# Last drain of the merging projection and the feed-forward norm placed behind the second weight split

**Trace summary.** How to read it: one execution, slowest core, us unless ns; L and a number is a source line. 1 busy time by engine, 2 the same in 40 slices (tenths; PEclk the granted TensorE clock), 3 DMA queues, 4 the chain that set the end, 5 groups by cost and what they waited for, 6 DMA issues and landing times.

```text
span 2734.8 us, 30664 instructions
## 1 busy us (share of the span) xinstructions
PE 2591.3 (95%) x11981; PEld 2147.4 (79%) x11981; DVE 1637.2 (60%) x1806; ACT 1212.2 (44%) x1630; POOL 10.8 (0%) x62
## 2 busy tenths in 40 slices
PE   1599879799999999999999999999999999999999
PEld 1477767688888888888888888888888888888887
DVE  6889687577554555556555675556555554455554
ACT  1345544444433444444444665454444344344443
POOL 0000000000000000000000000000000000000000
PEclk9999999899999999999999999999999999999999
DMA  9898558477655556555554584445555555555554
GB/s 382 304 346 319 179 201 295 177 261 278 225 188 197 185 186 200 197 185 185 185 185 157 162 270 140 137 143 190 177 185 184 199 186 198 188 187 196 187 197 139
DMA packets 254815, 566.08 MB, mean 207 GB/s; under 512 B 9967, under 2 KB 25068, under 8 KB 242156
## 3 DMA queue, kind: packets, MB, share of 16 engines
q1 hardware_dynamic: 252164, 562.87, 60.1%
q10 hardware_dynamic: 2538, 1.65, 0.2%
HBM read 562.39 MB, written 2.10 MB: 206 GB/s over the span
## 4 chain that ended last, share of the span: by engine, by line
PE 87%; DVE 7%; DMA 4%; issue 1%; ACT 1%; ACTq 0%; DVEq 0%
PE acc L470 80%; DVE acc_ada L1545 3%; PE tp L494 3%; DMA w_raw<-in_w_ada_dram 2%; DVE w_lo L429 2%; DMA w_raw<-in_w_in_dram 1%; PE sc L2977 1%; ACT w_hi L424 0%; PE sc L3069 0%; PE sc L3068 0%; PE sc L3085 0%; PE sc L2605 0%; PE tp L2700 0%; DMA rowsA<-in_g_norm_mix_dram 0%; PE tp L2790 0%
## 5 line engine op out<-in xcount | busy, mean ns | idle before, releaser
L429 DVE TENSOR_TENSOR w_lo<-w_raw,w_hi 128x1024 fp32r<-128x1024 f32 (+2 forms) x878 | 1053.4, 1217 | 582.3 <-ACT w_hi L424 574.2
L424 ACT ACTIVATE w_hi<-w_raw 128x1024 fp32r<-128x1024 f32 (+2 forms) x878 | 912.4, 1054 | 875.4 <-PE acc L470 783.7
L470 PE MATMUL acc<-w_hi,h_hi 128*128 128x512 f32 (+2 forms) x2272 | 713.9, 395 | 8.8 <-DVE h_lo L1630 4.4
L470 PE MATMUL acc<-w_lo,h_hi 128*128 128x512 f32 (+2 forms) x2272 | 700.6, 390 | 0.0
L470 PE MATMUL acc<-w_hi,h_lo 128*128 128x512 f32 (+2 forms) x2272 | 699.5, 389 | 0.0
L470 PEld LDWEIGHTS acc<-w_lo,h_hi 128*128 128x128 f32 x2272 | 428.0, 189 | 88.9
L470 PEld LDWEIGHTS acc<-w_hi,h_lo 128*128 128x128 f32 x2272 | 428.1, 189 | 88.6
L470 PEld LDWEIGHTS acc<-w_hi,h_hi 128*128 128x128 f32 x2272 | 417.6, 189 | 92.7 <-issue 7.2
L470 PE MATMUL acc<-w_hi,f_hi 128*128 128x512 f32 x864 | 268.7, 392 | 0.0
L470 PE MATMUL acc<-w_hi,f_lo 128*128 128x512 f32 x864 | 266.1, 389 | 0.0
L470 PE MATMUL acc<-w_lo,f_hi 128*128 128x512 f32 x864 | 266.0, 389 | 0.0
(11 more groups left out here) (423 smaller groups left out, 1686.6 us busy)
## 6 DMA issues: line engine op xcount, KB each, us to landing
w_raw<-in_w_ff_dram SPq DMA_DIRECT2D x128, 1024.0 KB, 5.2
w_raw<-in_w_in_dram SPq DMA_DIRECT2D x108, 1024.0 KB, 4.9
w_raw<-in_w_ada_dram SPq DMA_DIRECT2D x96, 1024.0 KB, 6.7
w_raw<-in_w_ffn_gate_dram SPq DMA_DIRECT2D x44, 1024.0 KB, 5.0
w_raw<-in_w_ffn_up_dram SPq DMA_DIRECT2D x44, 1024.0 KB, 5.0
w_raw<-in_w_ffn_down_dram SPq DMA_DIRECT2D x44, 1024.0 KB, 5.0
w_raw<-in_w_out_dram SPq DMA_DIRECT2D x32, 1024.0 KB, 5.1
w_raw<-in_w_up_fox_dram SPq DMA_DIRECT2D x8, 1024.0 KB, 5.0
```

Source lines behind the costliest of these rows:

```text
L424: nc.scalar.activation(dst, src, ACT.Copy).then_inc(hi_done, 1)
L429: nc.vector.tensor_tensor(dst, src, hi.bitcast(F32), ALU.subtract).then_inc(lo_done, 1)
L470: last = nc.tensor.matmul(acc[b][:, t, 0:width], st[:, kt, t * P:(t + 1) * P], w[:, slot, kt - 2 * j, 0:width], start=(kt == 0 and n == 0) ...
```

**Starting point.**

| | us |
|---|---|
| median of 3 runs | 2731.72 (2730.73 to 2732.98) |
| profiled execution, its own time | 2736.53 |
| span of the profile | 2734.8 |
| PE busy | 2591.3 (95%) |
| DVE busy | 1637.2 (60%) |
| ACT busy | 1212.2 (44%) |
| chain that ended last | PE 87%, DVE 7%, DMA 4%, issue 1%, ACT 1% |

**Reference program.**

```python
# D_MODEL = 2048, SEQ = 256, D_FF = 8192
mod = silu_c @ w_ada[l] + b_ada[l]
shift_m, scale_m, gate_m, shift_f, scale_f, gate_f = jnp.split(mod, N_MOD, axis=-1)
...
mix = jnp.concatenate([o_diff, o_mla], axis=-1) @ w_out[l]      # merging projection
x = x + gate_m[:, None, :] * mix

h = modulate(rmsnorm(x, g_norm_ffn[l]), shift_f, scale_f)       # feed-forward norm
f = jnp.square(jax.nn.relu(h @ w_ff1[l])) @ w_ff2[l]
x = x + gate_f[:, None, :] * f
```

**Modification.** On ScalarE and VectorE, the drain of the last `w_out` chunk, its squares and the feed-forward norm no longer stand before and behind four splits of `w_ff1`: splits 0 and 1 of `w_ff1` come first, then drain, squares and norm, then the pieces of h, one behind each further split. ScalarE evaluates a Sqrt on one column of `ident` behind split 0. In the first chunk of the first part, the two macs go behind splits 5 and 7 instead of 1 and 5. TensorE transposes three pieces ahead instead of two. `norm_scale` stands between the variance and the reciprocal.

```diff
@@ -432,31 +432,31 @@
             return (w_hi[:, h.slot(RING), 0:k, 0:width], w_lo[:, h.slot(RING), 0:k, 0:width],
                     raw[:, L.slot(RING), 2 * j:2 * j + k, 0:width])
 
-        def mac_after(nk, macs):
+        def mac_after(nk, macs, at_end=False):
 
             nl = -(-nk // 4)
-            return {0: (), 1: (0,), 2: (0, nl // 2)}[macs]
-
-        def load_of(nk, macs, j):
-
-            return j // 2 + sum(1 for q in mac_after(nk, macs) if q < j // 2)
-
-        def act_halves(act, nk, width, h, L, after=None, macs=0):
+            return (nl - 2, nl - 1) if at_end else {0: (), 1: (0,), 2: (0, nl // 2)}[macs]
+
+        def load_of(j, where):
+
+            return j // 2 + sum(1 for q in where if q < j // 2)
+
+        def act_halves(act, nk, width, h, L, after=None, where=()):
             for j in range(-(-nk // 2)):
-                Lj = L + load_of(nk, macs, j)
+                Lj = L + load_of(j, where)
                 hi, lo, src = half_places(h + j, Lj, j % 2, min(2, nk - 2 * j), width)
                 split_hi(act, h + j, Lj, j % 2, hi, src)
                 if after:
                     after(j)
 
-        def dve_halves(dve, nk, width, h, L, after=None, macs=0, mac=None):
+        def dve_halves(dve, nk, width, h, L, after=None, where=(), mac=None):
             nh = -(-nk // 2)
             for j in range(nh):
-                Lj = L + load_of(nk, macs, j)
+                Lj = L + load_of(j, where)
                 hi, lo, src = half_places(h + j, Lj, j % 2, min(2, nk - 2 * j), width)
                 split_lo(dve, h + j, lo, src, hi)
-                if (j % 2 == 1 or j == nh - 1) and j // 2 in mac_after(nk, macs):
-                    mac(mac_after(nk, macs).index(j // 2), Lj + 1)
+                if (j % 2 == 1 or j == nh - 1) and j // 2 in where:
+                    mac(where.index(j // 2), Lj + 1)
                 if after:
                     after(j)
 
@@ -525,12 +525,12 @@
                     n.load += 1
                     macs_so_far += 1
 
-            def weights(w, chunks, nk, row0=0, col0=0, uniform=None, widths={}, macs=0):
+            def weights(w, chunks, nk, row0=0, col0=0, uniform=None, widths={}, macs=0, macs_at_end=False):
                 nonlocal macs_so_far
                 nh, nl = -(-nk // 2), -(-nk // 4) + macs
-                where = mac_after(nk, macs)
 
                 def chunk(c):
+                    where = mac_after(nk, macs, macs_at_end and c.known() and c.k == 0)
                     def between(q, L):
                         if q in where:
                             ada(c.times(macs, macs_so_far) + where.index(q), L)
@@ -573,7 +573,7 @@
             weights(A["w_out"][0], 4, KD, macs=2)
             gate_bias(GATE_F, 2)
             for part in range(2):
-                weights(A["w_ff1"][0], 8, KD, col0=part * HALF1, macs=0 if part else 2)
+                weights(A["w_ff1"][0], 8, KD, col0=part * HALF1, macs=0 if part else 2, macs_at_end=part == 0)
                 weights(A["w_ff2"][0], 4, HALF1 // P, row0=part * HALF1)
             assert macs_so_far == 6 * KD
             w2 = A["w_in_2"][0]
@@ -744,6 +744,23 @@
                 act.wait_ge(S(tag + "_rstd"), 1)
                 scaled(tag, range(2))
 
+            def norm_under(tag, squares, made, piece):
+
+                def after(j):
+                    if j == 0:
+                        nc.scalar.activation(sc[0][:, 0:1], ident[:, 0:1], ACT.Sqrt)
+                    elif j == 1:
+                        squares()
+                        norm(tag)
+                        act.wait_ge(S("mod_made"), made)
+                        piece(0)
+                        piece(1)
+                    else:
+                        piece(j)
+                        if j == 2:
+                            scaled(tag, range(2, 4))
+                return after
+
             def modulated(tag, first_use, scale, shift):
 
                 def piece(p):
@@ -781,7 +798,7 @@
                 return after
 
             def weights(chunks, nk, drain, uniform=None, widths={}, first=None, late=None, macs=0, leave_last=False,
-                        during={}):
+                        during={}, macs_at_end=False):
 
 
                 nh, nl = -(-nk // 2), -(-nk // 4) + macs
@@ -798,7 +815,8 @@
                         if c.known() and c.k in during:
                             during[c.k](j)
                     act_halves(act, nk, widths.get(c.k, CW) if c.known() else CW, c.times(nh, n.half),
-                               c.times(nl, n.load), after, macs)
+                               c.times(nl, n.load), after,
+                               mac_after(nk, macs, macs_at_end and c.known() and c.k == 0))
 
                 chunk_loop(act, chunks, chunks if uniform is None else uniform, chunk)
                 if not leave_last:
@@ -1046,7 +1064,7 @@
                 chunk_squares("ff", c.k)
 
             weights(4, KD, lambda c: None, late=squares_of_x1, uniform=0, macs=2,
-                    first=split)
+                    first=split, leave_last=True)
             use += 1
 
             def relu_drain(c):
@@ -1066,10 +1084,10 @@
 
             for part in range(2):
                 ff_use, ff_half, ff_acc = use + 8 * (part == 0), n.half, n.acc
-                weights(8, KD, relu_drain, late=f_hi_out, macs=0 if part else 2, leave_last=True, first=first_chunk(
-                    lambda: (act.wait_ge(S("mod_made"), 3), norm("ff")),
-                    modulated("ff", use, gmod[:, KD:2 * KD], modT[:, 3 * KD:4 * KD]),
-                    lambda: scaled("ff", range(2, 4))) if part == 0 else None)
+                weights(8, KD, relu_drain, late=f_hi_out, macs=0 if part else 2, leave_last=True, macs_at_end=part == 0,
+                        first=norm_under("ff", lambda: squares_of_x1(At(3)), 3,
+                                         modulated("ff", use, gmod[:, KD:2 * KD], modT[:, 3 * KD:4 * KD]))
+                        if part == 0 else None)
                 use = ff_use + 16
 
                 def during_ff2(j):
@@ -1510,14 +1528,29 @@
                     V.tensor_scalar(xs[:, 1, cols], x[:, 1, cols], stat[:, 7:8], None, ALU.mult).then_inc(
                         S(tag + "_xs1"), 1)
 
-            def norm(tag):
+            def norm(tag, between=None):
                 dve.wait_ge(S(tag + "_sumsq"), 4)
                 token_sums(stat[:, 0:2], 0)
                 V.tensor_scalar(stat[:, 2:4], stat[:, 0:2], 1.0 / D, EPS, ALU.mult, ALU.add).then_inc(S(tag + "_var"), 1)
+                if between:
+                    between()
                 dve.wait_ge(S(tag + "_std"), 1)
                 link(V.reciprocal(stat[:, 6:8], stat[:, 4:6]))
                 dve.sem_inc(S(tag + "_rstd"), 1)
                 scaled(tag, range(2))
+
+            def norm_under(tag, drain, scale, piece):
+
+                def after(j):
+                    if j == 1:
+                        drain()
+                        norm(tag, scale)
+                        scaled(tag, range(2, 4))
+                        piece(0)
+                        piece(1)
+                    elif j > 1:
+                        piece(j)
+                return after
 
 
             bank, free = tp_wait(dve, At(0))
@@ -1676,7 +1709,9 @@
                         if c.known() and c.k in during:
                             during[c.k](j)
                     dve_halves(dve, nk, widths.get(c.k, CW) if c.known() else CW, c.times(nh, n.half),
-                               c.times(nl, n.load), after, macs, lambda o, L: mac(c.times(macs, macs_so_far) + o, L))
+                               c.times(nl, n.load), after,
+                               mac_after(nk, macs, macs_at_end and c.known() and c.k == 0),
+                               lambda o, L: mac(c.times(macs, macs_so_far) + o, L))
 
                 chunk_loop(dve, chunks, chunks if uniform is None else uniform, chunk)
                 if not leave_last:
@@ -1966,11 +2001,15 @@
                     o1_piece(j + 3)
 
 
-            weights(4, KD, add_gated(KD, S("x1_ready"), gate_m), macs=2, first=split)
-            mod_column(4, use)
+            x1_drain = add_gated(KD, S("x1_ready"), gate_m)
+            weights(4, KD, x1_drain, macs=2, first=split, leave_last=True)
+            scale_use = use
             use += 1
-            norm_scale(1, 4 * KD, vecB[:, 0:KD])
             ffc = 0
+
+            def last_x1():
+                x1_drain(At(3))
+                mod_column(4, scale_use)
 
             def square_drain(c):
                 a = c + ff_acc
@@ -1987,9 +2026,10 @@
 
             for part in range(2):
                 ff_use, ff_acc = use + 8 * (part == 0), n.acc
-                during_ff1 = (first_chunk(lambda: norm("ff"), modulated("ff", use), lambda: scaled("ff", range(2, 4))) if part == 0 else
-                              lambda j: x_drain(At(3)) if j == 1 else None)
```

(25 more changed lines are left out.)

**Outcome.** New time over old: 0.9956, so close to no change.

| | before | after |
|---|---|---|
| median, us (9 runs each) | 2735.57 (2730.13 to 2737.68) | 2722.39 (2717.59 to 2726.37) |
| ratio, 95% interval | | 0.9956 (0.9945 to 0.9967) |
| span of the profile, us | 2734.8 | 2722.5 |

A forecast was written before the change was run, and what follows sets the result against it. The prediction took TensorE to bound the kernel, though it idles 11.13 us at this boundary. Its terms, 9.1 + 3.8 + 0.4 = 13.3 us won, gave 2718.4 us, with a range from 2715.0 to 2723.5 us.

The forecast's parts named there:

- The first matmul 9.1 us earlier: At the boundary ahead of w_ff1: transposes start near 511.0 instead of 520.15, and from there to first matmul stays 3.4 us.
- The second stall goes, 3.8 us: In the first w_ff1 chunk: 1.9 us of TensorE idling behind a mac and 1.9 us of slow matmuls go.
- One group of transposes moves into the wait, 0.4 us: On TensorE, one group of transposes moves into the wait ahead of the first w_ff1 chunk, winning 0.4 us.
- The first 12 matmuls stay slow, 5.18 us: Start of w_ff1: 5.18 us at granted clock 0.50, since column sums and a shorter wait still stand ahead.
- The way in which it could have ended slower: First w_ff1 chunk: small waits hold the clock at 0.50 through eight halves, 46 us instead of 31, about 2737 us; slower 0.02.
- Nothing downstream gives it back: Behind the boundary: the time won is kept, as TensorE is the limit there; no size given.

**Why the prediction was right or wrong.**

Some words for what follows. A *half* is a block of weights of 128x1024, which ScalarE and VectorE split into two parts and TensorE uses in 12 matmuls. A *piece* is the part of the normalized input h that belongs to one half. A *mac* is one instruction of VectorE, 2.3 us long, that adds up the modulation. The *gap* runs from the end of `w_out` to the first matmul of `w_ff1`, and the *stage* from the same point to the end of the tenth half of `w_ff1`.

**The main cause.** TensorE idled at the boundary because the feed-forward norm stood behind four weight splits and a mac on VectorE, which took 8.1 us between the squares of x (end 509.03) and the variance (start 517.10). With the norm moved to right behind the drain, ahead of all splits, and nothing else but the pieces put behind their own splits, the kernel before took 0.9955 (0.9939 to 0.9972) of its time, its gap fell from 18.7 to 10.7 us and its stage from 55.3 to 44.6 us. The whole change brought 9.4 and 40.4 us, and 0.9956 (0.9945 to 0.9967).

**Forecast: 13.3 us less, faster.** Right in direction, and close in size: measured were 12.0 us by the ratio (9 to 15 us) and 13.2 us between the medians. That the sum meets the medians so closely is in part luck. The stage itself won 14.9 us, 1.6 us more than the sum, and outside the stage the profile after the change was 2.6 us slower. Two steps failed: the first 12 matmuls of `w_ff1`, held fixed at 5.18 us, took 4.05 us; and the later macs, named as part of what removes the second stall, had no share in it. Both are taken up below. The absolute time, 2722.39 us, is 4.0 us above the 2718.4 us forecast: the sum was taken off 2731.72 us, the median of three runs, while nine runs of the same kernel have a median of 2735.57 us.

**The first matmul 9.1 us earlier.** Right: 9.27 us, 8.0 us of it the splits and the mac and 1.3 us from variance to transposes, where the load of the Sqrt table had stood. The early Sqrt is worth less than the load's 1.28 us: with it taken out of the changed kernel, the load began while the variance was still computed, and cost 0.9 us.

**The second stall goes, 3.8 us.** Right in size (1.97 us of idle time and 1.84 us of slow matmuls went), wrong in a part of the reason. The prediction read the chain of waits (a mac, then a piece of h, then TensorE) as "the mac delays the piece", and counted on the macs going later and the pieces being made right behind their splits. The first did nothing: with the macs put back in their old places, the changed kernel had no stall, and with the second mac moved out of the way in the kernel before, the stall came two halves later, again 1.97 us, and nothing was won (0.9996, 0.9986 to 1.0006). The stall takes a mac and a piece made two splits late together. Counting halves, splits and pieces from 0: VectorE runs its program in order, and split 5 can't start before TensorE has used half 1, so piece 3, behind split 5 and the mac, comes 1.06 + 1.22 + 2.34 + 1.1 = 5.7 us behind the end of half 1 (531.95). TensorE has only half 2 and two groups of transposes to do meanwhile, until 535.70, 3.75 us; the difference is the 1.97 us of stall. Without the mac the piece would come in 3.4 us, an estimate from the same terms, and with the mac moved away there was indeed no wait at that half. Behind its own split, with two pieces transposed ahead, the piece came 0.33 and 0.42 us late in the changed kernel, and 0.34 us late in the kernel before with the norm first; with three transposed ahead, no wait was left.

**One group of transposes moves into the wait, 0.4 us.** Right: 0.44 us.

**The first 12 matmuls stay slow, 5.18 us.** This is the term of the sum that failed: 4.05 us, 1.1 us less. The prediction held it fixed since the column sums and a shorter wait still stand ahead of these matmuls. The clock did stand at 0.50 when the chunk began, as forecast (0.50 from 511.8 to 515.2), but it rose within the first 2.5 us of the chunk (mean 0.55, then 1.00 from 517.7), while before the change it still stood at 0.50 when 4 us had passed (527.0 to 527.5). Windows over the first 12 matmuls, of the changed kernel and of the changed kernel with the norm behind the fourth split (the granted clock is third from the end):

```profile
515.20:519.30 4.10, 4.09 (x15) 3.26 (x15) 3.51 (x6) 3.74 (x6) 0.00 (x0) 0.72 0.00 0
```

```profile
518.50:523.90 5.40, 5.39 (x15) 4.22 (x15) 2.11 (x4) 2.24 (x4) 0.00 (x0) 0.53 0.00 0
```

Over all eight traces these 12 matmuls took 4.05 to 5.49 us: 4.05 to 4.53 us in the four kernels with a gap of 9.4 to 10.3 us, 5.1 to 5.5 us in the four with 10.7 us or more. So a short gap and an early rise of the clock go together, with one trace for each kernel; no run shows that the one brings the other, and the cause stays open. In the changed kernel all the rest of the stage, from 519.3 to 546.3, ran at a granted clock of 1.00, 2.4 GHz.

**The way in which it could have ended slower**, with the clock at 0.50 through all eight halves, did not come: from the second half on, the 12 matmuls took 2.78 us, the full clock, and there was no wait between them. Even where waits of 0.33 and 0.42 us were left, with two pieces transposed ahead, the clock stayed at 1.00.

**Nothing downstream gives it back.** Not contradicted, as far as the traces can tell: behind the stage, the same program took 1.6 us more in the profile after the change, and the code ahead of the stage, the same but for two splits and a Sqrt, 1.0 us more. Both are smaller than the spread of the point where `w_out` ends over eight traces, 499.4 to 506.7 us, so one pair of profiles can't tell them from scatter.

**What to carry to other kernels.**

- At a boundary where a norm feeds the busiest engine, look at what stands between the last value that the norm needs and the norm, on engines that run in order. Here it was 8 us of work that could wait, on engines 44% and 60% busy.
- Work that comes "two steps late" in a loop is a hazard for whatever long instruction shares the engine: here, moving the long instruction only moved the stall. Put each product right behind the step that it belongs to, and keep one more in hand.
- A chain of waits names what ended last, not what to move. And a change of some 10 us in 2700 is read from its own stage in the trace: the same code ahead of it varied by 7 us from run to run.

**What the runs showed of the hardware.**

- The 32 one-column matmuls of the column sums took 3.63 us in the changed kernel and 4.36 us in the same kernel with the macs in their old places. The mean granted clock of that stretch was 1.00 in the first and 0.81 in the second; in the kernel before it was 0.85, at 4.18 us. There it stood at 1.00 up to 507.5, with TensorE busy throughout, and in the last microsecond of the column sums at 0.50, the 1.2 GHz level:

```profile
508.00:509.00 1.00, 1.00 (x5) 0.93 (x5) 0.00 (x0) 1.00 (x4) 0.00 (x0) 0.50 0.00 0
```

  So TensorE can be busy for a whole stretch by the profile and its clock still fall within it; what sets the moment isn't settled by these traces.
- A stall of 1.97 us in the first chunk was followed by 12 matmuls of 4.61 and 4.62 us in both kernels that had it; stalls of 0.33 to 0.42 us were followed by matmuls at full clock. Here are the windows behind the long stall, with the second mac later, and behind a short one, with the norm ahead of all splits:

```profile
539.70:544.40 4.70, 4.63 (x14) 3.58 (x15) 1.05 (x3) 0.00 (x0) 0.00 (x0) 0.64 0.84 314
```

```profile
535.70:538.70 3.00, 3.00 (x14) 2.45 (x15) 2.96 (x4) 1.65 (x3) 0.00 (x0) 1.00 1.01 393
```

- In the kernel before, eight matmuls of 512 columns took 3.42 us from start to start at the lower clock (524.55 to 527.97), 427 ns each, and 1.85 us at the higher (529.47 to 531.32), 231 ns each. The Trainium skill, page "TensorE: Matmul & The Clock Gate", section "Wait — 56ns, not 53.3ns?", gives 426.7 and 215.7 ns from start to start; by that, the slow ones agree, and the fast ones of this kernel are 7% longer.
